# Reading the 2048 highest experts of a product-key expert layer once, with one-hot gates, in one inference step of a hybrid decoder

### What does this kernel compute?

```python
def peer_block(x, wq, k1, k2, U, V):                      # x (N, 2048): 256 prompt + 64 sample tokens
    qq = (x @ wq).reshape(N, PEER_H, 2, PEER_DQ // 2)      # 8 heads, two halves of 128
    s1 = jnp.einsum('nhd,hkd->nhk', qq[:, :, 0], k1)       # 128 first keys
    s2 = jnp.einsum('nhd,hkd->nhk', qq[:, :, 1], k2)       # 128 second keys
    v1, i1 = lax.top_k(s1, PEER_TOPK)                      # 16
    v2, i2 = lax.top_k(s2, PEER_TOPK)
    cand = (v1[..., :, None] + v2[..., None, :]).reshape(N, PEER_H, 256)
    sc, ci = lax.top_k(cand, PEER_TOPK)
    e = (jnp.take_along_axis(i1, ci // PEER_TOPK, axis=-1) * N_KEYS
         + jnp.take_along_axis(i2, ci % PEER_TOPK, axis=-1))    # expert of 16384
    g = jax.nn.softmax(sc, axis=-1)
    act = jax.nn.gelu(jnp.einsum('nd,nhjd->nhj', x, U[e]), approximate=False)
    return jnp.einsum('nhj,nhjd->nd', g * act, V[e])
# y = rmsnorm(h + peer_block(rmsnorm(h, norm2_g), ...), final_norm_g), h the residual stream
```

### What was edited?

The experts with a first key of 112 or more (2048 of 16384) are no longer gathered: the indirect DMA skips indices above the bound, and a mask sets the dot of a skipped row to zero. For them, TensorE turns the tokens (dx), multiplies all 320 tokens with the 16 blocks of 128 u rows (du), ScalarE takes gelu into `share`; the expert numbers are turned (de), GpSimd makes one-hots of the second key and VectorE gate-weighted one-hots of the first, and TensorE multiplies the two for each token (dg) to a gate for each expert and token, which VectorE multiplies into `share`; TensorE multiplies `share` with the v blocks (dv), and VectorE adds the result to the residual. All of it is set beside chosen rounds of tiles 1 and 2. 79 rounds, in all three tiles, are in APART. The closing norms of tiles 0 and 1 move to rounds 306 and later.

```diff
+DN = 16
+NV = 8
+GT = 16
+DENSE_FROM = (NK - DN) * NK
...
+def turn_round(i):
+    return 130 + i // 3
+def hidden_round(n):
+    return 135 + n * 56 // DN
+def gates_round(c):
+    return 196 + 2 * c
+def ids_round(t):
+    return gates_round(8 * t) - 5
+def value_round(k):
+    return 237 + k * 66 // (4 * DN)
+CLOSING = 306
+def dense_units(r):
+    units = [("dx", i // 4, i % 4) for i in range(12) if turn_round(i) == r]
+    units += [("du", n) for n in range(DN) if hidden_round(n) == r]
+    units += [("de", t) for t in range(3) if ids_round(t) == r]
+    units += [("dg", c) for c in range((SEQ + TS) // GT) if gates_round(c) == r]
+    units += [("dv", *divmod(k, DN)) for k in range(4 * DN) if value_round(k) == r]
+    return units
...
-    APART = tuple(range(3, PH * PK - 4, 4))
+    APART = (*range(2, 122, 3), *range(132, 190, 5), *range(193, 234, 7), *range(238, 254, 3), *range(259, 304, 3))
...
+        for n in range(DN):
+            take(sp, ("pS", 2, 3) if n < 2 else ("du", n - 2))
+            sp.dma_start(dense_u[n % 2][:], a["dense_u"][n].rearrange("p (k e) -> p k e", k=KC)).then_inc(du_in[n % 2], 16)
+        take(sp, ("du", DN - 1))
         broadcast(gf, a["final_norm_g"], "gf_in")
+        for k in range(4 * DN):
+            d, n = divmod(k, DN)
+            if k >= NV:
+                m = k - NV
+                if m % DN == DN - 1:
+                    take(sp, ("dv", m // DN, 2))
+                else:
+                    sp.wait_ge(S["dv_used"], m - m // DN + 1)
+            sp.dma_start(dense_v[k % NV][:], UV_DR[DENSE_FROM + NK * n:DENSE_FROM + NK * n + NK, D + 512 * d:D + 512 * d + 512]).then_inc(dv_in[k % NV], 16)
...
-                    pe.wait_ge(S["y_done"], 1)
-            if t and j == 0:
...
+        def dense_turn(t, q):
+            b = open_bank(("dx", t, q))
+            if (t, q) == (0, 0):
+                pe.wait_ge(S["acc_saved"], 1)
+            for n in range(4):
+                mm = flip(b[:, n * P:(n + 1) * P], x2n[t][:, (4 * q + n) * P:(4 * q + n + 1) * P], P)
+            close(mm)
+        def dense_hidden(n):
+            b = open_bank(("du", n))
+            if n == 0:
+                for q in range(4):
+                    evacuated(pe, ("dx", 2, q))
+            pe.wait_ge(du_in[n % 2], 16 * (n // 2 + 1))
+            for k in range(KC):
+                mm = pe.matmul(b[:, 0:N], dense_u[n % 2][:, k, :], x2all[:, k, :], start=(k == 0), stop=(k == KC - 1))
+            close(mm)
+        def dense_ids(t):
+            b = open_bank(("de", t))
+            pe.wait_ge(S["ids_split"], t + 1)
+            for n in range(2):
+                flip(b[:, n * P:(n + 1) * P], ids_f[n][:], P)
+            close(flip(b[:, 2 * P:3 * P], gate[t][:].rearrange("p h k -> p (h k)"), P))
+        def dense_gates(c):
+            b = open_bank(("dg", c))
+            pe.wait_ge(S["which_key"], GT * (c + 1))
+            pe.wait_ge(S["which_tile"], c + 1)
+            for n in range(GT):
+                mm = pe.matmul(b[:, DN * n:DN * n + DN], key_hot[(GT * c + n) % (2 * GT)][:], tile_hot[c % 2][:, n, :], start=True, stop=True)
+            close(mm)
+        def dense_values(d, n):
+            k = DN * d + n
+            outs = [open_bank(("dv", d, t)) if n == 0 else bank[HOME["dv", d, t]] for t in range(3)]
+            if k == 0:
+                for c in range((SEQ + TS) // GT):
+                    evacuated(pe, ("dg", c))
+            pe.wait_ge(dv_in[k % NV], 16 * (k // NV + 1))
+            for t in range(3):
+                w = COLS[t]
+                mm = pe.matmul(outs[t][0:w, :], share[:, n, P * t:P * t + w], dense_v[k % NV][:], start=(n == 0), stop=(n == DN - 1))
+                if n == DN - 1:
+                    close(mm)
+            if n < DN - 1:
+                mm.then_inc(S["dv_used"], 1)
+        def one_round(r):
+            add_rows(r)
+            for what, *at_ in dense_units(r):
+                {"dx": dense_turn, "du": dense_hidden, "de": dense_ids, "dg": dense_gates, "dv": dense_values}[what](*at_)
...
+        def dense_work(r):
+            for what, *at_ in dense_units(r - 2):
+                if what == "dx":
+                    t, q = at_
+                    b = take(act, ("dx", t, q))
+                    w = COLS[t]
+                    give(nc.scalar.copy(x2all[:, 4 * q:4 * q + 4, P * t:P * t + w], b[:].rearrange("p (n w) -> p n w", n=4)[:, :, 0:w]), ("dx", t, q))
+                elif what == "du":
+                    b = take(act, ("du", at_[0]))
+                    give(nc.scalar.activation(share[:, at_[0], :], b[:, 0:N], ACT.Gelu), ("du", at_[0]))
+                elif what == "de":
+                    b = take(act, ("de", at_[0]))
+                    give(nc.scalar.copy(ids_t[at_[0] % 2][:], b[:, 0:3 * P].rearrange("p (n w) -> p n w", n=3)), ("de", at_[0]))
+            for t in range(2):
+                if r == CLOSING + t:
+                    evacuated(act, ("dv", 3, t))
+                    nc.scalar.activation(x2n[0][:], h1[t][:], ACT.Square, accum_out=nst[t][:, 0:1]).then_inc(S["close_sq"], 1)
+                    act.wait_ge(S["close_sq"], t + 1)
...
+        def key_rows(c, half):
+            if c == 0 and half == 0:
+                take(pool, ("du", DN - 1))
+            if c % 8 == 0 and half == 0:
+                evacuated(pool, ("de", c // 8))
+            if c >= 2 and half == 0:
+                take(pool, ("dg", c - 2))
+            for n in range(GT // 2 * half, GT // 2 * half + GT // 2):
+                at_ = GT * (c % 8) + n
+                nc.gpsimd.tensor_scalar(key_hot[(GT * c + n) % (2 * GT)][:], iota, ids_t[c // 8 % 2][:, 1, at_:at_ + 1], None, ALU.is_equal).then_inc(S["which_key"], 1)
         take(pool, ("wq", 0, 3))
         for t in range(3):
@@ -638,7 +791,12 @@
                 if r >= NG:
                     row_used(pool, r - NG)
                 nc.gpsimd.indirect_dma_start(out=rows_in[r % NG][:], out_offset=None, in_=UV_DR,
-                                             in_offset=bass.IndirectOffsetOnAxis(ap=ids[:, j:j + 1], axis=0)).then_inc(row_in[r % NG], 16)
+                                             in_offset=bass.IndirectOffsetOnAxis(ap=ids[:, j:j + 1], axis=0),
+                                             bounds_check=DENSE_FROM - 1, oob_is_err=False).then_inc(row_in[r % NG], 16)
+                for c in range((SEQ + TS) // GT):
+                    for half in range(2):
+                        if r == gates_round(c) + 1 + half:
+                            key_rows(c, half)
...
+                nc.vector.tensor_scalar(gathered[t][:, PK * h:PK * h + PK], slot[:, 0, :], float(NK - DN), None, ALU.is_lt).then_inc(S["mask_done"], 1)
...
+        def save_sums(t):
+            dve.wait_ge(S["acc_done"], sums_by(FIRST[t + 1] - 1))
+            dve.wait_ge(S["apart_done"], sum(1 for n in APART if n < FIRST[t + 1]))
+            for d in range(4):
+                part = slice(512 * d, 512 * d + 512)
+                ins = nc.vector.tensor_tensor(h1[t][:, part], h1[t][:, part], accs[t][d][:], ALU.add)
+            ins.then_inc(S["acc_saved"], 1)
+        def split_ids(t):
+            dve.wait_ge(S["e_done"], PH * (t + 1))
+            dve.wait_ge(S["gate_done"], PH * (t + 1))
+            if t:
+                take(dve, ("de", t - 1))
+            for n, (op, by) in enumerate(((ALU.logical_shift_right, 7), (ALU.bitwise_and, NK - 1))):
+                link(nc.vector.tensor_scalar(ids_u[n][:], expert[t][:].bitcast(U32), by, None, op))
+            for n in range(2):
+                ins = nc.vector.tensor_copy(ids_f[n][:], ids_u[n][:])
+            ins.then_inc(S["ids_split"], 1)
+        def tile_rows(c):
+            if c % 8 == 0:
+                evacuated(dve, ("de", c // 8))
+            if c >= 2:
+                take(dve, ("dg", c - 2))
+            hot = tile_hot[c % 2]
+            ids, rows_ = ids_t[c // 8 % 2], slice(GT * (c % 8), GT * (c % 8) + GT)
+            wide = lambda v: v.rearrange("p (t a) -> p t a", a=1).to_broadcast([P, GT, DN])
+            link(nc.vector.tensor_tensor(hot[:], wide(ids[:, 0, rows_]), iota[:, NK - DN:NK].rearrange("p (a n) -> p a n", a=1).to_broadcast([P, GT, DN]), ALU.is_equal))
+            nc.vector.tensor_tensor(hot[:], hot[:], wide(ids[:, 2, rows_]), ALU.mult).then_inc(S["which_tile"], 1)
+        def shares(c):
+            if c == 0:
+                for n in range(DN):
+                    evacuated(dve, ("du", n))
+            b = take(dve, ("dg", c))
+            part = share[:, :, GT * c:GT * c + GT]
+            give(nc.vector.tensor_tensor(part, part, b[:, 0:DN * GT].rearrange("p (t n) -> p n t", n=DN), ALU.mult), ("dg", c))
+        def add_dense(r, d):
+            part = slice(512 * d, 512 * d + 512)
+            dve.wait_ge(S["acc_saved"], 2 if r > FIRST[2] else 1)
+            dve.wait_ge(S["apart_done"], sum(1 for n in APART if n < r))
+            for t in range(3):
+                w = COLS[t]
```

(117 more changed lines are left out.)

22 lines of the change are left out of this document (11 added, 11 removed).

### Where does the old version spend its time?

How to read it: one execution, slowest core, us unless ns; L and a number is a source line. 1 busy time by engine, 2 the same in 40 slices (tenths; PEclk the granted TensorE clock), 3 DMA queues, 4 the chain that set the end, 5 groups by cost and what they waited for, 6 DMA issues and landing times.

```text
span 2428.2 us, 20903 instructions
## 1 busy us (share of the span) xinstructions
PE 2019.8 (83%) x7398; PEld 1126.0 (46%) x7398; DVE 1420.5 (58%) x2257; ACT 667.3 (27%) x1556; POOL 376.2 (15%) x368
## 2 busy tenths in 40 slices
PE   6999999997888898879898878777777777777776
PEld 6998899984673333334343433223222322212221
DVE  4434444555774776774544577777777544544444
ACT  4333432333661121231111223222222211211112
POOL 0000000010001222122222122211111212121121
PEclk8999999998998999889999989999999999999999
DMA  6535444437969999999999999999999999999997
GB/s 200 177 122 166 154 131 132 139 117 258 407 248 425 425 400 424 411 396 418 421 411 406 413 412 410 428 429 423 430 419 428 418 430 427 417 427 427 428 428 304
DMA packets 154961, 842.81 MB, mean 347 GB/s; under 512 B 11334, under 2 KB 97154, under 8 KB 108186
## 3 DMA queue, kind: packets, MB, share of 16 engines
q0 software_dynamic: 46080, 671.11, 65.6%
q1 hardware_dynamic: 108778, 170.37, 20.1%
HBM read 831.23 MB, written 10.21 MB: 347 GB/s over the span
## 4 chain that ended last, share of the span: by engine, by line
PE 44%; DMA 39%; DVE 9%; issue 4%; ACT 4%; SPq 0%; ACTq 0%; DVEq 0%; POOL 0%; POOLq 0%
DMA rows_in<-in_peer_uv,expert 38%; PE bank L329 16%; PE bank L1257 6%; PE bank L1258 6%; PE bank L1259 6%; DVE rows_in L726 5%; PE bank L416 3%; PE bank L1235 1%; ACT diag L521 1%; PE bank L376 1%; PE bank L377 1%; PE bank L378 1%; ACT dots L514 1%; ACT dots L508 1%; PE bank L1445 0%
## 5 line engine op out<-in xcount | busy, mean ns | idle before, releaser
L329 PE MATMUL bank<-rows_in,diag 128*128 128x512 f32 (+1 forms) x2312 | 1102.7, 623 | 333.3 <-ACT diag L521 333.2
L726 DVE CUSTOM_DVE_ANT_0 rows_in<-rows_in,x2n 128x2048 f32<-128x2048 f32 x320 | 733.4, 2292 | 631.0 <-DMA rows_in<-in_peer_uv,expert 630.5
L329 PEld LDWEIGHTS bank<-rows_in,diag 128*128 128x128 f32 (+1 forms) x2312 | 410.1, 185 | 1011.4 <-ACT diag L521 520.1
L640 POOL DMA_INDIRECT rows_in<-in_peer_uv,expert x320 | 348.6, 1089 | 1463.7 <-PE bank L329 1142.3
L508 ACT ACTIVATE dots<-dots 128x1 f32<-128x1 f32 x320 | 64.9, 203 | 1240.9 <-DVE dots L726 1240.8
L1257 PE MATMUL bank<-xnh,wh 128*128 128x336 f32 (+2 forms) x912 | 290.2, 318 | 3.9 <-DVE wl L1780 3.9
L1258 PE MATMUL bank<-xnl,wh 128*128 128x336 f32 (+2 forms) x912 | 286.1, 314 | 0.0
L1259 PE MATMUL bank<-xnh,wl 128*128 128x336 f32 (+2 forms) x912 | 285.9, 313 | 0.0
L1780 DVE TENSOR_TENSOR wl<-wring,wh 128x2048 fp32r<-128x2048 f32 (+1 forms) x57 | 130.2, 2284 | 235.6 <-ACT wh L1546 235.6
L1546 ACT CAST wh<-wring 128x2048 fp32r<-128x2048 f32 (+1 forms) x57 | 108.1, 1898 | 302.2 <-PE bank L1259 235.8
L1257 PEld LDWEIGHTS bank<-xnh,wh 128*128 128x128 f32 (+1 forms) x912 | 171.6, 188 | 12.3 <-issue 10.4
(11 more groups left out here) (311 smaller groups left out, 1373.5 us busy)
## 6 DMA issues: line engine op xcount, KB each, us to landing
wring<-in_w_in SPq DMA_DIRECT2D x28, 2048.0 KB, 8.0
wf<-in_peer_wq SPq DMA_DIRECT2D x16, 1024.0 KB, 7.8
wk<-in_peer_wq SPq DMA_DIRECT2D x32, 512.0 KB, 10.5
wf<-in_w_out SPq DMA_DIRECT2D x14, 1024.0 KB, 10.3
wk<-in_w_out SPq DMA_DIRECT2D x28, 512.0 KB, 10.4
kT<-in_keys_t SPq DMA_DIRECT2D x16, 512.0 KB, 7.2
vpage<-in_cache_v SPq DMA_DIRECT2D x16, 512.0 KB, 6.7
rows_in<-in_peer_uv,expert POOLq DMA_INDIRECT x320, 12.2
```

The source lines that it names most:

```text
L329: mm = pe.matmul(accs[t][d][0:w, :], diag[(sums_by(r) - 1) % ND][:, 0:w], rows_in[r % NG][:, D + 512 * d:D + 512 * d + 512], start=(r == 0 ...
L640: nc.gpsimd.indirect_dma_start(out=rows_in[r % NG][:], out_offset=None, in_=UV_DR, in_offset=bass.IndirectOffsetOnAxis(ap=ids[:, j:j + 1], ...
L726: nc.vector.tensor_tensor_reduce(u, u, x2n[t][:], 1.0, 0.0, ALU.mult, ALU.add, dots[t % 2][:, j:j + 1]).then_inc(S["dot_done"], 1)
```

### How fast was the old version?

| | before |
|---|---|
| median of 3 runs | 2433.04 us |
| span of the profiled execution | 2428.2 us |
| TensorE matmul busy | 2019.8 us (83%) |
| VectorE busy | 1420.5 us (58%) |
| ScalarE busy | 667.3 us (27%) |
| GpSimd busy | 376.2 us (15%) |
| HBM read | 831.23 MB |
| mean DMA rate over the span | 347 GB/s |

### What happened to the run time?

New time over old: 1.0881, so slower.

The changed kernel takes 2648.97 us (median of 4 runs, 2642.19 to 2649.96) against 2432.54 us: a ratio of 1.0881, 95% interval 1.0862 to 1.0901, so 8.8% slower. Its profiled execution has a span of 2646.8 us against 2428.2 us.

A forecast was written before the change was run, and what follows sets the result against it. The prediction took the DMA queues to bound the gather, with TensorE close behind and replacing them in tiles 1 and 2. Its terms, -55 + 11 + 25, gave about -19 us: 2414 us, range 2360 to 2470.

The forecast's parts named there:

- +36 us for tiles 1 and 2: Tiles 1 and 2: 11 us lost as TensorE replaces DMA as the limit, plus some 25 us for hidden units and one-hots.
- The 25 us for hidden units in one piece and for key one-hots ahead of gathers: Tiles 1 and 2: 9 us hidden units before a four-buffer ring, and one-hots before gathers on GpSimd, cost some 25 us.
- Tile 0: 55 of 79 us gained, as skipped rows fall unevenly: Tile 0, 128 rounds: 34 MB less saves 79 us at most; uneven engines and near-full TensorE leave 55 us.
- Net 50 MB less, 119 us if DMA stayed the only limit: Gather phase: 84 MB skipped less 34 MB of expert reads, at 424 GB/s 119 us, but TensorE prevents this.
- TensorE gets 271 us more than it gives and has 260 us idle, so tiles 1 and 2 lose 11 us: Tiles 1 and 2: TensorE's net +271 us exceeds 260 us idle from 1400 us on, so it replaces DMA as limit.
- predicted 418: TensorE's added passes in tiles 1 and 2: hidden 159 us, value 174 us, gate 85 us.
- The 0.472 us that a pass given back was to free: Tiles 1 and 2: 39 rows moved from TensorE to VectorE free 39 x 8 passes x 0.472 us, 147 us.
- The other side: a lower granted clock, near 2470 us: TensorE's clock falls to 0.86 to 0.95; tiles 1 and 2 grow 80 us or more, tile 0 gains 45; slower 0.31.

### Why was the prediction wrong?

Predicted was 2414 us, 19 us faster; measured was 2649 us, 216 us slower. The sum had -55 us for tile 0 and +36 us for tiles 1 and 2; measured were -7 and about +220. Main cause of the outcome: GpSimd made 320 one-hots of 825 ns in the same order as the gathers, which drew 40 rounds out from 197 to 319 us. With the one-hots of 18 of the 20 groups left out the kernel fell from 2649 to 2565.7 us. The second cause: the skip, which was to pay for everything, brought almost nothing, 1.4% when it was put into the old kernel alone.

- *The 25 us for hidden units in one piece and for key one-hots ahead of gathers.* The mechanism was named, the size was not worked out: the prediction gives no row for a one-hot on GpSimd. Eight one-hots and a gather a round were 7.9 us against the 4.9 us of a round; the one-hots cost 82 us. That is the step that failed most.
- *Tile 0: 55 of 79 us gained, as skipped rows fall unevenly.* It gained 6.8 us, and 2 to 11 in six runs with the same code there. The rows do fall unevenly over 16 DMA engines, but the prediction took this for a correction when it decides the matter: with one row in eight skipped by key, some engine has its full eight rows in every round. With the same number of rows skipped, but one for each engine in every round, the old kernel took 2313.88 us, 119 us less than before; with rows skipped by key, 2404.64 us. Even so spread, the skip shortened tile 0 by 39 us and not by 55. The Trainium skill's page "DMA: Bandwidth & Descriptors" (section "The descriptor swizzle") gives engine = 8 x (partition >> 6) + ((partition >> 2) & 7) for a transfer to 128 partitions. The traces agree with its grouping (they do not number the engines): of 210 ways of dealing partitions out it is the one that fits the order of the packets, 874 of 919 pieces against 506 for the next, and skipping one partition of each of its groups was the only fixed set of three that gained.
- *Net 50 MB less, 119 us if DMA stayed the only limit.* The bytes were right, 80.5 MB less and 33.6 MB more. The prediction turned them into time at 424 GB/s and set this aside for TensorE's sake alone. In the old kernel nearly all 16 engines were always at work, and with uneven rows they aren't. Of moments 20 ns apart from 2000 to 2200 us, 16 or more packets were in flight in 98% before, in 65% with rows skipped by key, in 90% with even skipping.
- *TensorE gets 271 us more than it gives and has 260 us idle, so tiles 1 and 2 lose 11 us.* The passes were sized well in sum: 140.4 us hidden, 193.0 us values and 106.6 us gates are 440 us, predicted 418. (The 0.472 us that a pass given back was to free stands in no row; from 1400 us on the old trace gives 758.1 us for 1619, 0.468.) But idle time was spent as if it could all be filled. Beside the hidden products and beside the value products TensorE was busy 95 and 94% with the queues at 0.92 and 0.93, both near full, and these stretches grew by 44 us each. With the one-hots out, taking most products out gave back 19 and 6 us (the 6 within the scatter), most loads 8 and 15, both 36 and 22: neither alone set the time.
- *The other side: a lower granted clock, near 2470 us.* While the gates were made the clock did fall to 0.76, but it did not set the time there: with 15 of 16 gate products left out the clock was 0.74, TensorE stood idle for 142 of 320 us, and the time was the same. Beside the hidden and value products, where TensorE was busiest, it was 0.98.

Not settled: with the one-hots and most dense products and loads left out the kernel still took 2494.15 us, 62 us more than before and 90 us more than with the skip alone. Some 52 us of the 90 lie beside the hidden and value products, of which a quarter and 20 of 48 were still made, and 27 us in the 40 rounds of the gates. Rows moved to VectorE are a candidate, not shown.

### What carries over to other kernels?

Leaving out rows of a gather pays only as far as the fullest DMA engine has fewer of them: count rows by the engine that carries them, not by bytes. Before work is put on the engine that also issues the transfers, add its time per round to the issue and compare that with the round; here the sum was 7.9 us against 4.9, and the queues fell to 0.63 however much bandwidth was saved. And idle time of an engine close to the bound isn't room for as much work, when a second resource beside it is nearly full as well.

### What did the runs show of the hardware?

- A skipped row of an indirect gather isn't gone: the count of packets stayed 46080, and each skipped row stands as a packet of 4 bytes and 9 ns, against 611 ns for a row of 16 KB.
- Uneven skipping can be slower than none. With 16 fixed partitions on eight of the engines skipped, the old kernel went from 2437 to 2487 us, although the other engines had the same eight rows as ever: packets of 16 KB took 681 ns in the mean instead of 621, with a median of 611 and 612. Part of the tail are packets that follow no other, as on an engine that has stood idle: of those from 1500 to 2300 us, 541 of 17331 began when no other packet was ending, against 41 of 20701 before, and these 541 took 1.16 us in the median. Why the rounds themselves grew longer is open.
- A GpSimd comparison on 128x128 float32 took 825 ns in the mean, and eight of them from 4.66 to 10.38 us, because some waited for VectorE. In the trace of the changed kernel 278 of the 320 took 590 to 652 ns. Forty took 1.70 to 2.78 us: each of these began within a dot or a row addition of VectorE (or less than 30 ns before it) and ended 0.39 to 0.74 us after that one's end. That is about 73 of the 260 us that the one-hots took. The Trainium skill's page "SBUF — State Buffer" (section "Who interferes with whom") says that VectorE instructions with two SBUF inputs contend with GpSimd instructions that read SBUF, and the dots are such. The trace agrees, with the forty.
